# Two groups of small attention matmuls issued half by half instead of alternating halves

**Trace summary.** How to read it: one execution, slowest core, us unless ns; L and a number is a source line. 1 busy time by engine, 2 the same in 40 slices (tenths; PEclk the granted TensorE clock), 3 DMA queues, 4 the chain that set the end, 5 groups by cost and what they waited for, 6 DMA issues and landing times.

```text
span 2284.2 us, 61174 instructions
## 1 busy us (share of the span) xinstructions
PE 2164.4 (95%) x25926; PEld 1858.0 (81%) x25926; DVE 1672.4 (73%) x4495; ACT 782.7 (34%) x2008; POOL 652.4 (29%) x875
## 2 busy tenths in 40 slices
PE   0389999999999999999999999999999999999996
PEld 0388888888888888888888888888888888888874
DVE  5887777777777777777777777777777777777764
ACT  0533333333333333333333333333333333333332
POOL 0022323322323332232333223233323233322322
PEclk9999999999999999999999999999999999999998
DMA  7100000000000000000000000000000000000000
GB/s 297 53 21 31 2 30 30 31 31 31 30 2 31 31 30 30 31 22 10 31 31 30 31 31 10 23 30 31 30 31 30 2 30 31 30 31 30 21 2 28
DMA packets 26321, 75.19 MB, mean 33 GB/s; under 512 B 5129, under 2 KB 9538, under 8 KB 25026
## 3 DMA queue, kind: packets, MB, share of 16 engines
q1 hardware_dynamic: 26050, 71.29, 8.9%
HBM read 54.50 MB, written 16.78 MB: 31 GB/s over the span
## 4 chain that ended last, share of the span: by engine, by line
PE 92%; DVE 4%; DMA 1%; ACT 1%; issue 0%; SPq 0%; POOLq 0%; POOL 0%; DVEq 0%; ACTq 0%
PE bank L402 37%; PE bank L594 14%; PE bank L409 11%; PE bank L417 9%; PE bank L432 4%; PE bank L452 3%; PE bank L436 2%; PE bank L562 1%; PE bank L528 1%; DVE w_raw L1204 1%; PE bank L549 1%; PE bank L380 1%; PE bank L471 1%; PE bank L440 1%; PE bank L457 1%; PE bank L444 1%
## 5 line engine op out<-in xcount | busy, mean ns | idle before, releaser
L402 PE MATMUL bank<-xt_half,w_raw 128*128 128x128 f16 x15360 | 933.6, 220 | 54.8 <-DVE w_raw L1204 54.3
L402 PEld LDWEIGHTS bank<-xt_half,w_raw 128*128 128x128 f16 x15360 | 896.4, 98 | 62.3 <-DVE w_raw L1204 54.5
L867 DVE SCALAR_TENSOR_TENSOR qkv<-conv_in,cols,qkv 128x128 f32<-128x128 f32 x1152 | 431.3, 416 | 3.5
L409 PE MATMUL bank<-w_raw,xt_half 128*128 128x264 f16 (+1 forms) x1536 | 283.0, 328 | 0.0
L1261 POOL TENSOR_TENSOR cw<-mt,small 128x256 f32<-128x256 f32 x160 | 114.7, 725 | 394.4 <-PE bank L432 373.3
L409 PEld LDWEIGHTS bank<-w_raw,xt_half 128*128 128x128 f16 x1536 | 147.9, 98 | 77.7 <-issue 5.3
L694 ACT ACTIVATE work<-bank 128x256 f32<-128x256 f32 x160 | 61.3, 383 | 397.8 <-PE bank L436 397.8
L594 PE MATMUL bank<-w_o,inv_t 128*128 128x512 f16 x768 | 171.0, 379 | 2.1 <-DVE inv_t L1140 2.1
L594 PE MATMUL bank<-w_o,out_b_half 128*128 128x512 f16 x768 | 171.0, 379 | 0.0
L659 ACT ACTIVATE tanh_c<-qkv 128x512 f32<-128x512 f32 x96 | 60.5, 630 | 270.2 <-DVE qkv L867 270.2
L594 PEld LDWEIGHTS bank<-w_o,inv_t 128*128 128x128 f16 x768 | 73.8, 98 | 85.5 <-DVE inv_t L1140 2.4
(11 more groups left out here) (219 smaller groups left out, 3765.6 us busy)
## 6 DMA issues: line engine op xcount, KB each, us to landing
x_in<-in_x_dram SPq DMA_DIRECT2D x32, 512.0 KB, 4.3
y_out<-in_x_dram SPq DMA_DIRECT2D x32, 512.0 KB, 4.0
out_dram<-y_out SPq DMA_DIRECT2D x32, 512.0 KB, 2.9
w_raw<-in_w_in_dram SPq DMA_DIRECT2D x8, 1024.0 KB, 12.2
w_o<-in_w_out_dram SPq DMA_DIRECT2D x8, 512.0 KB, 12.7
w_raw<-in_w_in_dram SPq DMA_DIRECT2D x8, 384.0 KB, 11.3
w_raw<-in_w_in_dram SPq DMA_DIRECT2D x8, 256.0 KB, 12.1
rot_tab<-in_rotary_dram SPq DMA_DIRECT2D x32, 64.0 KB, 3.9
```

The costliest lines, as they stand in the source:

```text
L402: last = mm(dst[:, 128 * b:128 * b + 128], w_half[:, c, ws, col:col + 128], xt_half[:, xs, c, :], start=(c == 0 and ws + xs == 0), stop=(c ...
L409: last = mm(dst[:, 0:n_col], xt_half[:, xs, c, :], w_half[:, c, ws, col:col + n_col], start=(c == 0 and ws + xs == 0), stop=(c == NC - 1 a ...
L867: last = v.scalar_tensor_tensor(dst, conv_in[:, b, i:i + TOK], tap, dst, ALU.mult, ALU.add)
```

**Timings so far.**

| | before |
|---|---|
| time, median of 3 | 2285.99 us |
| the profiled execution's own time | 2285.99 us |
| its span in the trace | 2284.2 us |
| TensorE (PE) busy | 2164.4 us, 95% |
| weight loads (PEld) busy | 1858.0 us, 81% |
| VectorE (DVE) busy | 1672.4 us, 73% |
| ScalarE (ACT) busy | 782.7 us, 34% |
| GpSimd (POOL) busy | 652.4 us, 29% |
| mean granted TensorE clock | 0.994 |

**Reference program.**

```python
def sliding_window_sink_attention(q, k, v, sinks):
    ...
    kw = jnp.concatenate(k_blocks, axis=2)
    vw = jnp.concatenate(v_blocks, axis=2)
    ...
    scores = jnp.einsum('bnqhgd,bnkhd->bnhgqk', qc, kw) * (SW_HEAD_DIM ** -0.5)
    scores = jnp.where(mask[None, :, None, None, None, :], scores, -jnp.inf)
    sink = jnp.broadcast_to(sinks.reshape(1, 1, SW_KV_HEADS, SW_GROUP, 1, 1),
                            scores.shape[:-1] + (1,))
    p = jax.nn.softmax(jnp.concatenate([scores, sink], axis=-1), axis=-1)[..., :-1]
    out = jnp.einsum('bnhgqk,bnkhd->bnqhgd', p, vw)
```

**Patch.** In both groups of matmuls the loop over `half` becomes the outermost one. The same matmuls are issued with the same operands and waits, into the same places; only their order within the group differs, and the signal stands at the last of the new order.

```diff
-                for c in range(4):
-                    for a in range(2):
-                        k0 = CHUNK if first and a == 0 else 0
-                        for half in range(2):
-                            rows_ = slice(64 * half, 64 * half + 64)
+                for half in range(2):
+                    rows_ = slice(64 * half, 64 * half + 64)
+                    for c in range(4):
+                        for a in range(2):
+                            k0 = CHUNK if first and a == 0 else 0
                             last = mm(bank[4 + half][64 * a:64 * a + 64, 128 * c + k0:128 * c + 128],
                                       q_t[rows_, c, 64 * a:64 * a + 64],
                                       k_win[rows_, c // 2, CHUNK * a + k0:CHUNK * a + 128], start=True, stop=True)
...
-                for kv in range(2):
-                    for a, v in enumerate((v_win, v_tok[1 - p])):
-                        for half in range(2):
+                for half in range(2):
+                    for kv in range(2):
+                        for a, v in enumerate((v_win, v_tok[1 - p])):
                             hh = 4 * half + 2 * kv
                             last = mm(heads(6)[64 * half:64 * half + 64, 2 * kv:2 * kv + 2, 64 * a:64 * a + 64],
                                       v[:, 64 * kv:64 * kv + 64], soft[:, hh:hh + 2, 64 * a:64 * a + 64],
                                       start=True, stop=True)
```

**Forecast.** The prediction took TensorE to bound the kernel; lost overlap in scores and value products, less handovers, made 1.3 to 1.5 us per tile, 41 to 48 us over 32 tiles. Taking 45 gave 2331 us, 8 in 10 between 2313 and 2343.

**Effect.** Change in run time: +1.3%.

| | before | after |
|---|---|---|
| time, median | 2285.45 us (2283.93 to 2289.23) | 2315.89 us (2314.6 to 2316.67) |
| span of the profiled execution | 2284.2 us | 2314.2 us |
| PE busy | 2164.4 us | 2194.2 us |
| DVE busy | 1672.4 us | 1675.6 us |
| ACT, POOL busy | 782.7, 652.4 us | 782.7, 652.4 us |

The ratio is 1.0129, with a 95% interval of 1.0114 to 1.0144: the kernel is 30.4 us slower. The time before is from the runs beside it on the same chip.

The account below looks back on a forecast made before the run.

Parts of the forecast that it names:

- TensorE bounds the kernel, so the added time reaches the end whole: Whole kernel: TensorE holds 92% of the chain that ended last, so time added between 300 and 2200 us arrives almost whole.
- The overlap before, four quarters in the scores and two halves in the value products: Both groups before the change: 33 ns per score record and 64 ns per value-product record, against 111 ns on the whole array.
- The size of the loss: Both groups with `half` outermost: 0.74 us more for scores, 0.75 us for value products, 1.3 to 1.5 us per tile.
- the handover: Where the half changes, once in each group: the two sides can still overlap, giving back up to 0.1 us each.
- The forecast's sum: Both groups over 32 tiles: 1.3 to 1.5 us per tile, 41 to 48 us in all, taken as 45.
- The forecast's rival: TensorE's queue: matmuls several places apart also overlap, so time stays at 2286 us; chance of the same time 0.06.

**Why the direction was right and the size too large.**

- **Main cause.** The matmuls of these two groups occupy a quarter or a half of TensorE's array, and several run at once if they stand close together in the program. Putting all of one half ahead of the other takes much of that overlap away: the scores went from 1.04 to 1.52 us per tile and the value products from 1.03 to 1.51 us. That is 0.96 us per tile, or 30.7 us in 32 tiles, against the 30.4 us measured. With the scores alone reordered the kernel took 15.7 us more, with the value products alone 15.9 us more.
- **TensorE bounds the kernel, so the added time reaches the end whole: right.** Between 300 and 2200 us TensorE had no idle time before or after, at a granted clock of 1.00 (2.4 GHz). By the measure of a typical tile the two groups lengthened by 30.7 us, and the span of the profiled execution by 30.0 us.
- **The overlap before, four quarters in the scores and two halves in the value products: right.** A float32 record of 128 columns on the whole array took 111 ns, one of the scores 33 ns, one of the value products 64 ns. The single records of a tile before the change show it directly: the first records of the four quarters start within 0.020 us, and later records of one quarter follow each other at 0.109 us. The Trainium skill's page "TensorEngine Tiling (Array Packing)", section "Key Properties", says that different tiles of the array can load weights and multiply in parallel; the trace agrees, with those 33 and 64 ns.
- **The size of the loss: too large.** This is the step that failed. The forecast added 0.74 us per tile for the scores and 0.75 us for the value products, and gave back at most 0.1 us each for the handover, the moment at which one half's last matmuls overlap with the other's first. It had a busy part of the array hold up everything behind it, so that only the last record of one half could overlap with the first of the other. In fact the second half began just behind the fifth of the first half's eight records, about 0.49 us after the first half had begun and with three records still to start. A part's eight records then begin about four to five steps of 109 ns after the other's, not seven. Each group gained 0.48 us, not 0.65 to 0.75; the handover gave back 0.26 us in the scores (1.78 less 1.52) and 0.27 in the value products.
- **The time lay within the range by the width of the range.** The forecast's sum came to 41 to 48 us, so 2327 to 2334 us. The change cost 30.4 us, and 2316 us is outside that sum; it is inside the stated range of 2313 to 2343 us around 2331, near its low end, only because the range was wider than the sum, and nothing in the forecast said why it reached down that far.
- **The forecast's rival, that the engine looks several places ahead in its queue and the time stays at 2286 us: such passing exists, but reaches less far than the change needs.** With the half changing after every two matmuls on a part of the array instead of after four, the four records that stand together for one part cost hardly anything: the kernel took 2.5 us more (ratio 1.0015, 1.0004 to 1.0027). With eight records together, as in the change, the second half passes only the last three. With the scores issued quarter by quarter, nearly every handover came at the same place, 0.49 us after the quarter before, in a run that was 47.5 us slower.
- **How this stands to a rule on paper.** The Trainium skill's page "TensorE: Matmul & The Clock Gate", Part 3, section "The mechanism", says that matmuls start and end strictly in program order. The starts in these traces differ: in the changed value products four records of one operand (two of each half) start in a row where program order has only two. With the half changing after every two matmuls on a part, strict starts would by estimate have cost 35 us (five more steps of 109 ns in each of 2 groups and 32 tiles), and the run cost 2.5 us. The measurement decides for the starts here; the ends in such a trace are modelled and do not bear on it.
- **Still open.** What is counted when the engine stops looking past waiting matmuls, the records or their weight loads, is not told apart here. It is not a fixed time: in the first tile the score matmuls on one column half move 64 columns instead of 128, and their records follow each other at about 0.058 us. With the scores issued quarter by quarter the second quarter of that tile began 0.288 us after the first instead of 0.494, and again just behind the fifth of its eight records. It goes by part of the array: three were waiting where one part was busy, and three on each, six in all, where two quarters were.

**What to carry to other kernels.**

Where small matmuls use different quarters or halves of the array, alternate them in the innermost loop; on an engine without idle time the order alone was worth 1.3% here. The order need not alternate at every matmul: runs of two float32 matmuls per part cost next to nothing here (2.5 us), and runs of four made each group nearly half as long again (1.04 to 1.52 us). Price such a group from its start to the start of the next group, divide by its records, and compare that with a record on the whole array: here the ratio was 111 to 33 ns for quarters and 111 to 64 ns for halves, which tells how many parts ran at once and what a bad order can cost.

**What the runs showed of the hardware that was not expected.**

A matmul started ahead of up to three earlier records on each busy part of the array that it did not need itself; the program's order was not the order of the starts. On one part, the first record of a group was followed by its second after 0.160 us and the later ones came at 0.109 us, so its fifth started at 0.487 us and a handover is 0.49 us long.
